# Splits of x moved ahead of later weights, the first products reordered, and a shorter factor in block 5

**Profiler page.** How to read it: one execution, slowest core, us unless ns; L and a number is a source line. 1 busy time by engine, 2 the same in 40 slices (tenths; PEclk the granted TensorE clock), 3 DMA queues, 4 the chain that set the end, 5 groups by cost and what they waited for, 6 DMA issues and landing times.

```text
span 1168.0 us, 15865 instructions
## 1 busy us (share of the span) xinstructions
PE 1155.7 (99%) x5706; PEld 959.6 (82%) x5706; DVE 753.3 (64%) x1021; ACT 621.9 (53%) x957; POOL 64.7 (6%) x77
## 2 busy tenths in 40 slices
PE   8999999999999999999999999999999999999997
PEld 6787888888878888888898887788888888888886
DVE  5977656656585665655668789555745756466464
ACT  6687544445558655444456455556654455354344
POOL 3001000000000100000040042000000000000000
PEclk9999999999999999999999999999999999999999
DMA  9543555555555455555556555434556546555542
GB/s 299 187 136 121 170 191 191 186 193 185 155 153 162 162 180 192 185 190 187 180 177 219 165 165 164 140 111 132 179 186 194 182 140 211 189 192 185 194 152 87
DMA packets 95170, 203.44 MB, mean 174 GB/s; under 512 B 7885, under 2 KB 11109, under 8 KB 95120
## 3 DMA queue, kind: packets, MB, share of 16 engines
q1 hardware_dynamic: 93632, 199.61, 51.9%
q0 software_dynamic: 1184, 3.04, 0.9%
q10 hardware_dynamic: 304, 0.14, 0.0%
HBM read 201.70 MB, written 1.06 MB: 174 GB/s over the span
## 4 chain that ended last, share of the span: by engine, by line
PE 94%; DMA 2%; DVE 2%; ACT 1%; POOL 0%; issue 0%; SPq 0%; ACTq 0%
PE pair L723 17%; PE pair L725 17%; PE pair L724 17%; PE pair L836 8%; PE turn_ps L836 8%; PE pair L838 4%; PE turn_ps L838 4%; PE score L725 4%; PE score L723 4%; PE score L724 4%; PE turn_ps L754 3%; DVE w_lo L1737 1%; DMA raw<-in_attn_w_in 1%; DMA raw<-in_w_ple_gate 1%; DMA raw<-in_mlstm_w_in 0%; PE score L1155 0%
## 5 line engine op out<-in xcount | busy, mean ns | idle before, releaser
L1737 DVE TENSOR_TENSOR w_lo<-raw,w_hi 128x1024 fp32r<-128x1024 f32 (+2 forms) x380 | 456.0, 1225 | 176.8 <-ACT w_hi L1284 175.9
L1284 ACT ACTIVATE w_hi<-raw 128x1024 fp32r<-128x1024 f32 (+2 forms) x380 | 388.7, 1048 | 223.3 <-DMA raw<-in_mlp_w 63.0
L723 PE MATMUL pair<-w_hi,a_both 128*128 128x512 f32 (+3 forms) x544 | 219.0, 403 | 5.9 <-DVE a_both L1755 4.3
L725 PE MATMUL pair<-w_hi,a_both 128*128 128x512 f32 (+3 forms) x544 | 210.3, 386 | 0.0
L724 PE MATMUL pair<-w_lo,a_both 128*128 128x512 f32 (+3 forms) x544 | 209.4, 385 | 0.0
L836 PE MATMUL pair<-a_both,w_hi 128*128 128x512 f32 x384 | 142.9, 399 | 0.0
L836 PE MATMUL turn_ps<-a_both,w_hi 128*128 128x512 f32 x384 | 141.6, 397 | 0.0
L723 PEld LDWEIGHTS pair<-w_hi,a_both 128*128 128x128 f32 x544 | 102.4, 188 | 27.8 <-DVE a_both L1755 7.2
L725 PEld LDWEIGHTS pair<-w_hi,a_both 128*128 128x128 f32 x544 | 102.2, 188 | 20.8
L724 PEld LDWEIGHTS pair<-w_lo,a_both 128*128 128x128 f32 x544 | 102.6, 189 | 18.8 <-issue 1.2
L838 PE MATMUL pair<-a_both,w_lo 128*128 128x256 f32 x384 | 107.8, 281 | 0.0
(11 more groups left out here) (390 smaller groups left out, 1653.7 us busy)
## 6 DMA issues: line engine op xcount, KB each, us to landing
raw<-in_mlp_w SPq DMA_DIRECT2D x128, 512.0 KB, 3.2
raw<-in_w_in SPq DMA_DIRECT2D x64, 512.0 KB, 3.5
raw<-in_w_up SPq DMA_DIRECT2D x32, 512.0 KB, 3.3
raw<-in_w_down SPq DMA_DIRECT2D x32, 512.0 KB, 3.2
raw<-in_attn_w_in SPq DMA_DIRECT2D x24, 512.0 KB, 4.5
raw<-in_mlstm_w_in SPq DMA_DIRECT2D x24, 512.0 KB, 3.8
raw<-in_w_br SPq DMA_DIRECT2D x16, 512.0 KB, 4.6
raw<-in_attn_w_out SPq DMA_DIRECT2D x8, 512.0 KB, 3.6
```

The source lines that it names most:

```text
L723: pe.matmul(o, hi, whi, start=start, stop=False)
L725: return pe.matmul(o, lo, whi, start=False, stop=stop)
L1284: act.activation(w_hi[:, k % RING, 0:n], raw[:, k % RING, 0:n], ACT.Copy).then_inc(hi_ready, 1)
L1737: dve.tensor_tensor(w_lo[:, k % RING, 0:n], raw[:, k % RING, 0:n], w_hi[:, k % RING, 0:n], ALU.subtract).then_inc(lo_ready, 1)
```

**Timings so far.**

- time, median of 3 runs: 1167.35 us (1166.67 to 1167.94)
- profiled execution: 1169.77 us, span 1168.0 us
- TensorE (PE) busy: 1155.7 us, 99%
- VectorE (DVE) busy: 753.3 us, 64%
- ScalarE (ACT) busy: 621.9 us, 53%
- GpSimd (POOL) busy: 64.7 us, 6%
- PE matmuls waiting for `a_both` of VectorE: 4.3 us in 3 waits, the longest 2.8 us

**Reference program.**

```python
for layer in range(2):                                   # blocks 1 and 2 of x
    mix = diff_attention(rmsnorm(h, attn_norm), w_in, ...) if layer == 0 else \
          mlstm_mixer(rmsnorm(h, mlstm_norm), mlstm_w_in, ...)   # (h @ w_in first)
    h = h + mix
    h = h + square(relu(rmsnorm(h, mlp_norm[layer]) @ mlp_w1[layer])) @ mlp_w2[layer]
x = rmsnorm(h, final_norm)                               # x4 in the kernel
proj = rms_norm(x, norm_mix) @ w_in_2                    # block 5: the factor of x5 rests on that of x4
...                                                      # retention, latent attention, mlp
gate = sigmoid(rms_norm(x, norm_ple) @ w_ple_gate)       # last block, x7
return x + gate * (p_l @ w_ple)
```

**Patch.** The number of loads of x goes from three to four, of two chunks each, and the last stands behind the load of the third weight unit. The first group of products takes all products with `w_hi` first and those with `w_lo` last. The small loads of GpSimd start after the third weight unit has landed, and one constant moves to another queue. In block 2 and the last block `ahead` is shorter up to the split of the later x chunks. In block 5 the factor of x5 is made ahead of that of x4, from sums that are ready.

```diff
@@ -654,7 +653,7 @@
         def _(sp):
             def load_x(n):
 
-                cols = (slice(0, S), slice(S, HALF), slice(HALF, D))[n]
+                cols = slice(2 * n * P, 2 * (n + 1) * P)
                 src = w["x"][0, :, cols].rearrange("(t p) n -> p t n", p=P)
                 sp.dma_start(x[:, :, cols], src).then_inc(x_loaded[n], 16)
 
...
@@ -687,13 +686,14 @@
                 for name, rows in GAIN_ROWS[1:]:
                     at = GAIN[name]
                     sp.dma_start(gain_rows[at:at + rows, :], gain_source(name)).then_inc(gains_loaded, 16)
+                sp.dma_start(square[:, 5, :], w["c_square"][:, 5, :]).then_inc(flip_loaded, 16)
                 sp.dma_start(square[:, 1:5, :], w["c_square"][:, 1:5, :]).then_inc(squares_loaded, 16)
 
             for item in stream:
                 if item[0] == "unit":
                     _, k, src, chunks, ncols = item
                     load(k, src, chunks, ncols)
-                    if k < 2:
+                    if k < 3:
                         load_x(k + 1)
                     if k == RING - 1:
                         load_small()
...
             def x_turn(v, c):
 
                 if v == 0:
-                    pe.wait_ge(x_loaded[min(c // 2, 2)], 16)
+                    pe.wait_ge(x_loaded[c // 2], 16)
                 elif v == 5:
                     pe.wait_ge(x_ready, x_version(4, 2 if c < 4 else 4))
                 else:
...
@@ -788,17 +788,20 @@
                 def unit(u):
                     k, c0, n = u
                     wait_source(g["source"], c0 + n - 1)
-                    if k == 0:
-                        pe.wait_ge(lo_half, 1)
-                        for tt in range(TT):
-                            rows = slice(tt * P, (tt + 1) * P)
-                            product(ps[:, tt, :], hi[:, 0, rows], lo[:, 0, rows], w_hi[:, 0, 0:HALF],
-                                    w_lo[:, 0, 0:HALF], True, False)
-                        pe.wait_ge(lo_ready, 1)
-                        for tt in range(TT):
-                            rows = slice(tt * P, (tt + 1) * P)
-                            last = product(ps[:, tt, :], hi[:, 1, rows], lo[:, 1, rows], w_hi[:, 0, HALF:],
-                                           w_lo[:, 0, HALF:], False, False)
+                    if name == "q0":
+                        parts = [(c0 + j, tt, slice(tt * P, (tt + 1) * P), slice(j * HALF, (j + 1) * HALF))
+                                 for j in range(n) for tt in range(TT)]
+                        for c, tt, rows, cols in parts:
+                            if k == 0 and c == tt == 0:
+                                pe.wait_ge(hi_half, 1)
+                            elif tt == 0 and c == max(c0, 1):
+                                pe.wait_ge(hi_ready, k + 1)
+                            pe.matmul(ps[:, tt, :], hi[:, c, rows], w_hi[:, k, cols], start=c == 0, stop=False)
+                            pe.matmul(ps[:, tt, :], lo[:, c, rows], w_hi[:, k, cols], start=False, stop=False)
+                        pe.wait_ge(lo_ready, k + 1)
+                        for c, tt, rows, cols in parts:
+                            last = pe.matmul(ps[:, tt, :], hi[:, c, rows], w_lo[:, k, cols], start=False,
+                                             stop=c == last_c)
                         last.then_inc(unit_used, 1)
                         return
                     pe.wait_ge(lo_ready, k + 1)
...
@@ -1372,7 +1375,6 @@
 
             act.dma_start(square[:, 0, :], w["c_square"][:, 0, :]).then_inc(const_loaded, 16)
             act.dma_start(gain_rows[0:DC, :], gain_source(GAIN_ROWS[0][0])).then_inc(gains0_loaded, 16)
-            act.dma_start(square[:, 5, :], w["c_square"][:, 5, :]).then_inc(flip_loaded, 16)
             wait_turn(act, "gains0")
             act.activation(gains[:, 0:DC], turn_bank("gains0")[:, 0:DC], ACT.Copy).then_inc(turn_act, 1)
             act.wait_ge(turn_act, 1)
...
@@ -1383,6 +1385,8 @@
             split_to[0] = 1
             split_turn("x0.2")
             split_until(1)
+            split_turn("x0.4")
+            split_turn("x0.6")
 
             def setup_slot():
 
...
@@ -1429,7 +1433,7 @@
                                    turn_bank(turn_name).rearrange("p (h s) -> p h s", h=2), ACT.Copy)\
                         .then_inc(turn_act, 1)
 
-            dense("q0", {0: lambda: (split_turn("x0.4"), split_turn("x0.6")), 1: lambda: x_squares(0)}, ahead=2)
+            dense("q0", {1: lambda: x_squares(0)}, ahead=2)
             act.wait_ge(rstd_ready, 1)
             empty_qk("q0", 0)
             dense("k0", {2: setup_slot})
...
@@ -1468,8 +1472,8 @@
             split_until(groups["mq"]["units"][0][0] + 2)
             split_turn("x2.0")
             split_turn("x2.2")
-            dense("mq", {0: lambda: (split_turn("x2.4"), split_turn("x2.6")), 2: lambda: x_squares(2)},
-                  slice(0, 3), AHEAD_0)
+            dense("mq", {0: lambda: (split_turn("x2.4"), split_turn("x2.6"))}, slice(0, 1), AHEAD // 2)
+            dense("mq", {2: lambda: x_squares(2)}, slice(1, 3), AHEAD_0)
             dense("gate")
             wait_group(act, "gate")
             act.activation(gate_rows[0:2 * ML_H, :], group_ps("gate")[0:2 * ML_H, 0, 0:S], ACT.Copy).then_inc(group_act, 1)
...
@@ -1706,12 +1710,13 @@
             split_turn("x7.2")
             for n in range(2):
                 cols = slice(n * HALF, (n + 1) * HALF)
-                dense(f"pl{n}", ahead=AHEAD - 2 + n)
+                dense(f"pl{n}", ahead=AHEAD // 2 + n)
                 empty(f"pl{n}", [ple[:, tt, cols] for tt in range(TT)])
             for n in range(2):
                 cols = slice(n * HALF, (n + 1) * HALF)
                 if n == 0:
-                    dense("pg0", {0: lambda: (split_turn("x7.4"), split_turn("x7.6")), 2: lambda: x_squares(7)})
+                    dense("pg0", {0: lambda: (split_turn("x7.4"), split_turn("x7.6"))}, slice(0, 1), AHEAD // 2)
+                    dense("pg0", {2: lambda: x_squares(7)}, slice(1, 4))
                     act.wait_ge(rstd_ready, 8)
                     empty("pg0", [gate[:, tt, cols] for tt in range(TT)], ACT.Sigmoid, row_norm(7))
                 else:
...
@@ -1857,14 +1862,15 @@
 
             split_turn("x0.0")
             dve.wait_ge(hi_half, 1)
-            dve.tensor_tensor(w_lo[:, 0, 0:HALF], raw[:, 0, 0:HALF], w_hi[:, 0, 0:HALF], ALU.subtract)\
-                .then_inc(lo_half, 1)
+            dve.tensor_tensor(w_lo[:, 0, 0:HALF], raw[:, 0, 0:HALF], w_hi[:, 0, 0:HALF], ALU.subtract)
             dve.wait_ge(hi_ready, 1)
             dve.tensor_tensor(w_lo[:, 0, HALF:], raw[:, 0, HALF:], w_hi[:, 0, HALF:], ALU.subtract)\
                 .then_inc(lo_ready, 1)
             split_to[0] = 1
             split_turn("x0.2")
             split_until(1)
+            split_turn("x0.4")
+            split_turn("x0.6")
 
             def bias_slot():
 
...
@@ -2127,7 +2133,8 @@
                         dve.scalar_tensor_tensor(ml_o[:, tt, cols], ml_n[:, tt, h, 0:ML_V], r_sc[:, tt, h:h + 1],
                                                  ml_o[:, tt, cols], ALU.mult, ALU.mult).then_inc(ml_y, 1)
 
-            dense("mq", {0: lambda: (split_turn("x2.4"), split_turn("x2.6"))}, slice(0, 3), AHEAD_0)
+            dense("mq", {0: lambda: (split_turn("x2.4"), split_turn("x2.6"))}, slice(0, 1), AHEAD // 2)
+            dense("mq", None, slice(1, 3), AHEAD_0)
             dense("gate")
             dense("mq", {3: ml_gates}, slice(3, 4))
             dense("mk", {0: ml_log_forget, 1: ml_cumulated, 2: lambda: convolve(0),
...
@@ -2396,10 +2403,14 @@
             mlp_end(2, 6, "x7")
 
 
-            dense("pl0", ahead=AHEAD - 2)
-            dense("pl1", ahead=AHEAD - 1)
+            dense("pl0", ahead=AHEAD // 2)
+            dense("pl1", ahead=AHEAD // 2 + 1)
             for n in range(2):
-                dense(f"pg{n}", {0: lambda: (split_turn("x7.4"), split_turn("x7.6"))} if n == 0 else None)
+                if n == 0:
+                    dense("pg0", {0: lambda: (split_turn("x7.4"), split_turn("x7.6"))}, slice(0, 1), AHEAD // 2)
+                    dense("pg0", None, slice(1, 4))
+                else:
+                    dense("pg1")
                 parts = [(tt, slice(0, HALF)) for tt in range(TT)] if n == 0 else [part[:2] for part in TAIL]
                 for i, (tt, cols) in enumerate(parts):
                     dve.wait_ge(group_act, groups[f"pg{n}"]["act_end"] - len(parts) + i + 1)
...
@@ -2441,6 +2452,7 @@
             mark(pool.memset(ones_row[0:1, :], 1.0))
             own()
             pool.memset(mhalf[:, :], -0.5).then_inc(set_ready, 1)
+            pool.wait_ge(landed[2], 16)
             for i, name in enumerate(("attn_lambda_q1", "attn_lambda_k1", "attn_lambda_q2", "attn_lambda_k2")):
                 pool.dma_start(lam_in[0:1, i, :], w[name]).then_inc(lam_loaded, 16)
```

(17 more changed lines are left out.)

**Effect.** Change in run time: -0.15%.

The changed kernel takes 1165.68 us (median of 22 runs, 1163.37 to 1167.85), the kernel before in the same comparison 1166.96 us (22 runs, 1165.64 to 1169.58). The ratio is 0.9985, interval 0.9978 to 0.9991: faster by 0.1 to 0.2%, and 0.9 us above the range that was given.

What follows compares the result with a forecast made beforehand. The matrix engine was taken to bound the kernel, busy 1155.7 of 1168.0 us. Terms 2.76 + 0.95 + 0.4 + 0.6 = 4.7 us off 1167.35 gave 1162.6 us, range 1161.0 to 1164.8.

Steps and rivals of the forecast that it cites:

- Last block: TensorE's 2.76 us wait at 1147.49 for the low half of the third pair of x chunks goes whole.
- Block 2: The 0.95 us wait at 312.87 for the low half of the third pair of x chunks goes.
- Head: First product starts 0.6 us earlier, 0.63 us wait goes, new wait up to 1 us for last x quarter; net 0.6 us.
- Block 5: A 0.47 us wait for an evacuation shrinks by 0.4 us, as a GpSimd step of about 1.08 us leaves the chain.
- Nearly all of it on the path that sets the end: Whole kernel: nearly all of the 4.7 us saved was to shorten the path that sets the end.

**Why the prediction was wrong on the size.**

The main cause: over half of the forecast gain of 4.7 us was one wait of 2.76 us of TensorE in the last block, and that wait belonged to the profiled execution and not to the kernel. In that execution the weights of the last block's gate took 8.1 us to land. When the same kernel was traced again they took 5.2 us, and there was no wait in the last block at all. With the shorter lookahead of the last block alone (ScalarE and VectorE split fewer units of weights before they split x), the median fell by 0.33 us (ratio 0.9991, interval 0.9980 to 1.0003); with all of the change but this, the kernel kept a gain of 2.16 us. With two loads put in so that the weights land late every time, the kernel before took 4.5 us more and showed a wait of 2.71 us, and with the shorter lookahead beside the same loads its median was 0.3 us above the kernel before, with an interval around no change (ratio 0.9996, 0.9986 to 1.0007). The gain that was measured, 1.3 us between the medians, comes mainly from outside the last block, and of that the 1.1 us of block 2 are the part that every trace shows.

Point by point:

- Last block, a wait of 2.76 us that was to go whole: this is the step that failed. The mechanism was right and the term mis-sized: it measured 0.33 us in the median, and its interval reaches from 0.4 us more to 2.3 us less. Weights that are not yet needed stood ahead of x on ScalarE, and x first cures most of it: with the late loads put in, the wait fell from 2.71 to 1.09 us. But this pays only in executions with late landings. There the wait costs more than itself: in the kernel with all but this part, the matmuls behind a wait of 2.10 us ran at half the clock, eight of them in 3.52 us (1144.78 to 1148.30) instead of 1.82, another 1.7 us.
- Block 2, 0.95 us: right. From the turns (transposes of x) at its start to the first turns behind its mixer it took 109.12 to 109.45 us in five traces with the old order, and 108.15 to 108.17 in three with the new: 1.1 us in the mean, also where the old order's wait was only 0.68 us.
- Head, 0.6 us net with a new wait of up to 1 us: right in kind. The turns of q started at 33.80 to 34.30 us in five traces with the old head and at 32.95, 33.07 and 33.37 with the new, 0.9 us earlier in the mean; the new wait for the last quarter of x was 0.23, 0.68 and 0.77 us. Not all of this reaches block 2, which starts 0.4 us earlier in the mean: in two of the three traces with the new head the stretch from the turns behind block 1's mixer to block 2, which the change leaves as it was, took 181.24 us, and in the six other traces 180.51 to 180.66. No trace shows why.
- Block 5, 0.4 us, from a GpSimd step of 1.08 us that leaves the chain to the factor: the chain got only 0.55 us shorter, as the steps that are left fell beside VectorE's subtractions and took longer (the sum 1.05 us instead of 0.19, the power 1.59 instead of 0.72). The factor was ready 18.82 to 18.83 us behind the block's first turns in three traces with the new order, and 19.37 to 19.40 in four of five with the old (20.33 in the fifth). But in the two traces compared first the wait stayed, 0.42 us after 0.47: ScalarE, which needs the factor, had gone on to a split of weights that it waited for. From the block's first turns to the turns of its first product's result the stretch is 26.11 to 27.07 us in five traces with the old order, 26.43 in the mean, and 25.53 to 26.17 with the new, 25.93 in the mean. The gain of 0.5 us is less than the scatter, so it is not shown.
- "Nearly all of it on the path that sets the end": for the three parts outside the last block the time does not contradict it. They sum to 1.1 + 0.9 + 0.5 = 2.5 us, at the upper end of the 1.0 to 2.6 us of the measured ratio (0.9985, interval 0.9978 to 0.9991); the medians lie 1.3 us apart.

The forecast took its largest term from one execution whose own time, 1169.77 us, stood 1.8 us above the highest of the three times given beside it (1166.67 to 1167.94). That difference in the table was the warning: some of the waits in that trace could not be in the median.

What stays open: how often the weights land late, and why. In a second comparison on another chip the same two kernels stood 3.8 us apart in the median (ratio 0.9965, interval 0.9950 to 0.9980), near the 4.7 us of the forecast; the first comparison, with 22 runs of each, has 1.3 us. That the difference comes from how often late landings met the kernel before fits its longest run there (1172.63 us against 1169.58), but it was argued and not shown. So this second figure does not bear out the forecast's largest term: no trace of the kernel before was taken on that chip.

**What to carry to other kernels.**

Where a wait stands behind a transfer, look at how long that transfer took to land in this execution, and compare the profiled execution's own time with the median before counting the wait as gain: a trace of an execution that took longer than the median shows the waits that made it longer. On an engine that works in order, put what is needed next ahead of what may land late; here that bought 0.33 us in the median and, as far as 12 runs show, took off the upper end (none above 1168.45 us, where six of 23 had been). Parts whose length repeats from trace to trace, like block 2 here (within 0.33 us with the old order and 0.02 with the new, for a gain of 1.1), are those whose gain can be forecast from one trace.

**What the runs showed of the hardware that was not expected.**

The same six loads of 512 KB in the same place took 4.8, 5.0, 5.2, 6.4, 7.5 and 8.1 us to land in the median in six traces without added loads, and hardly anything else of this program moves in that stretch. No run here shows why.

TensorE's granted clock fell to half, from 2.4 to 1.2 GHz, behind waits of 2.10 us (the change without the last block's part), 2.45 us (the second trace of the changed kernel) and 2.71 us (the kernel before with two loads put in), and stayed up behind one of 2.76 us in the first trace of before and one of 1.09 us. Matmuls of 512 columns then start 0.43 us apart instead of 0.23, and the wait of 2.10 us became a loss of 3.8. The Trainium skill, "TensorE: Matmul & The Clock Gate", section "Wait — 56ns, not 53.3ns?", has 426.7 and 215.7 ns from start to start for that size at the two levels; the trace agrees with the first, and its 0.23 us is a little over the second.

A GpSimd sum or product on 128x2 values took 0.19 us while VectorE stood still and 1.05 to 1.11 us beside VectorE's subtractions of 1.2 us each, a power 0.68 to 0.72 us where it began while VectorE stood still and 1.12 to 1.66 us where it began inside a subtraction (block 5 of all eight traces), so that the chain of three steps in block 5 cost 3.9 us after the change (604.97 to 608.88). The Trainium skill, "SBUF — State Buffer", section "Who interferes with whom", says that the two engines share a pair of ports under an exclusive lock; the trace agrees in that the first two of the three steps end within 0.2 us of a subtraction.
